# Alternating both directions' buffers over the other tokens' chunks in a gated-attention scan

## The chip, the cores and the metric

The kernel runs on the 8 cores of one Trainium2 chip. Each core computes three chunks of 64 tokens of the result (two cores for the short sequence, six for the long one) and no core talks to another. The time is that of the slowest core in device microseconds (us); three runs of the kernel before gave a median of 1704.87 us, from 1702.33 to 1716.16. Each engine of a core has its own instruction queue and executes it in order: TensorE (PE; its weight loads are PEld), VectorE (DVE), ScalarE (ACT), GpSimd (POOL) and SyncE (SP, which issues transfers). They wait for each other by semaphores.

## What is computed

One encoder layer: a feed-forward half step, a token mixer (gated linear attention, GLA, beside an RWKV-7 recurrence, both in two directions), cross-attention into memory tokens, another half step. The change lies in the scan of the GLA. The reference for one direction, cut to what matters:

```python
b = cumsum(log_a, axis=3)                     # within a chunk of 64 tokens
scores = where(prefix_mask, einsum(q*exp(b - b_ref), k*exp(b_ref - b)), 0)
o_intra = einsum(scores, v)
kv = einsum('bhncd,bhnce->nbhde', k * exp(b_last - b), v)
def step(S, inp):                             # over chunks
    dec, kv_n = inp
    return dec[..., None] * S + kv_n, S
o_inter = einsum(q * exp(b), S_prev)
o = o_intra + o_inter
```

There are 4 heads with 64 key and 128 value features; a chunk's product `kv` is a 64x128 matrix per head, and the state `S` is a decayed sum over all earlier (or, backward, later) chunks.

## The kernel before

**Tokens.** Each core holds 16 chunks: 13 chunks of other tokens (`OTHERS`), ordered so that those before and those after its own tokens are run through as one forward scan each, and 3 own chunks at the end. For the 13, only the state is needed; masks in `place` reset the state between the two scans, and "captures" add the finished state into the forward or the backward state of the own chunks. For the 3 own chunks both directions are scanned at once, as two lanes d = 0 and 1, and answers are computed.

**Buffers.** Nearly all tiles exist twice, one for each lane: `v_now`, `ko_pair` (staged operands), `v_rows`, `kt_pair` (transposed operands), and four banks of PSUM: `TURN` for transpositions, `KV` for products, `S_AT` for scores, `O_AT` for answers. In the kernel before, the 13 other chunks all use lane 0 (`lanes`, L1519); lane 1 is idle until the own chunks.

**One chunk of other tokens.** GpSimd stages: it copies the values to `v_now` (L1549) and writes the masked keys to `ko_pair` (L1550). It may do so once the previous transposition of that lane has read the buffers. TensorE transposes both with the identity into bank `TURN` (four operations, L1577 and L1579, here called the transposition of a chunk). ScalarE copies the bank out to `v_rows` and `kt_pair` (L1639, L1640). TensorE multiplies the two into bank `KV` (L1601, two products, each recorded as two passes: the product of a chunk). VectorE decays the state and adds the bank (L1668, two instructions); after five of the 13 chunks a capture follows (L1652), after the last a second one. TensorE's next product into the bank waits for that update.

**The order on TensorE** is written out by hand, as a loop over chunks s:

```python
# transposition of s (L1570), then
keep_busy(s, 2)                     # L1581, only for s < OTHERS
# scores of s, own chunks only (L1582)
# product of s (L1592), then
keep_busy(s, 2)                     # L1604
# answers of s, own chunks only (L1605)
```

`keep_busy` (L1560) issues filler products of 128x512 elements that nobody reads, into lane 1's `O_AT` bank. They stand in the 13 chunks alone. Ten more open the stage.

**Own chunks.** Per lane and chunk TensorE computes scores (L1589) and answers (L1617, L1618, added in one bank), ScalarE spreads the keys (L1631), VectorE masks queries into `qs_pair` (L1680), writes the causal triangle of the scores into `s_pair` (L1686), adds answers to `o` (L1697) and updates the lane's state (L1703). GpSimd, besides staging, copies queries to `q_now` (L1556).

**Transfers.** SyncE issues two at the start: the constants, for which GpSimd's first staging waits, and the memory tokens for a later stage. None is issued in the loop. The stage lies between two block barriers; the next stage is a layer norm.

Of the kernel before, what the change touches and what calls it, by code (L numbers as in the profile page):

```python
# [17 lines left out]
ALU = mybir.AluOpType  # L18
# [5 lines left out]
P = 128  # L24
# [9 lines left out]
C = 64  # L34
OWN_CHUNKS = 3
T = T_SAMPLE
N_CHUNKS = T // C
OTHERS = N_CHUNKS - OWN_CHUNKS
# [1454 lines left out]
def gla_scan_phase(nc, a, xh, v, k_out, q_in, k_in, q_st, decay, decay_back, place, out, mem):  # L1493

    with ExitStack() as ctx:
# [19 lines left out]
        cleared, captured, passed, out_zeroed = m.sem("cleared"), m.sem("captured"), m.sem("passed"), m.sem("out_zeroed")  # L1516
        block = ctx.enter_context(nc.Block())
        N = N_CHUNKS
        lanes = lambda s: (0,) if s < OTHERS else (0, 1)  # L1519
        chunk = lambda s, d: s if d == 0 else N - 1 - (s - OTHERS)  # L1520
        nth = lambda s, d: s if d == 0 else s - OTHERS
        own = lambda s: s - OTHERS
        at_own = lambda s, d: slice((chunk(s, d) - OTHERS) * C, (chunk(s, d) - OTHERS + 1) * C)

        def keys_at(s, d):
            first = chunk(s, d) * C if d == 0 else T + (chunk(s, d) - OTHERS) * C
            return slice(first, first + C)

        @block.sync
# [28 lines left out]
        @block.tensor  # L1558
        def _(pe):
            def keep_busy(s, count):  # L1560

                if s < OTHERS:
                    for _ in range(count):
                        pe.matmul(bank(1, O_AT), xh[:, 0, 0:P], xh[:, 0, 0:BANK], start=True, stop=True)

            keep_busy(0, 10)
            pe.wait_ge(consts_in, 16)
            for s in range(N):
                for d in lanes(s):  # L1570
                    i = nth(s, d)
                    pe.wait_ge(staged[d], 2 * (i + 1))
                    if i:
                        pe.wait_ge(rows_v[d], i)
                        pe.wait_ge(rows_k[d], i)
                    for p in range(2):
                        pe.transpose(bank(d, TURN)[:, p * P:(p + 1) * P], v_now[d][:, 2 * p:2 * p + 2].rearrange("p a t -> p (a t)"), ident)  # L1577
                    for p in range(2):
                        mm = pe.transpose(bank(d, TURN)[:, (2 + p) * P:(3 + p) * P], ko_pair[d][:, p].rearrange("p a t -> p (a t)"), ident)  # L1579
                    mm.then_inc(turned[d], 1)  # L1580
                keep_busy(s, 2)  # L1581
                if s >= OTHERS:  # L1582
                    for d in range(2):
                        pe.wait_ge(q_staged[d], own(s) + 1)
                        pe.wait_ge(keyed[d], 2 * own(s) + 2)
                        if own(s):
                            pe.wait_ge(masked[d], own(s))
                        for p in range(2):
                            mm = pe.matmul(bank(d, S_AT)[:, p * C:(p + 1) * C], k_pair[d][:, p].rearrange("p a t -> p (a t)"),  # L1589
                                           q_now[d][:, p], start=True, stop=True)  # L1590
                        mm.then_inc(scored[d], 1)
                if s < N - 1:  # L1592
                    for d in lanes(s):
                        i = nth(s, d)
                        pe.wait_ge(rows_v[d], i + 1)
                        pe.wait_ge(rows_k[d], i + 1)
                        if i:

                            pe.wait_ge(updated[d], 2 * i)
                        for p in range(2):  # L1600
                            mm = pe.matmul(bank(d, KV)[:, p * P:(p + 1) * P], kt_pair[d][:, p].rearrange("p a t -> p (a t)"),  # L1601
                                           v_rows[d][:, p], start=True, stop=True)
                        mm.then_inc(taken[d], 1)
                    keep_busy(s, 2)  # L1604
                if s >= OTHERS:  # L1605
                    for d in range(2):
                        pe.wait_ge(masked[d], own(s) + 1)
                        pe.wait_ge(paired[d], own(s) + 1)
                        pe.wait_ge(rows_v[d], nth(s, d) + 1)
                        if own(s):  # L1610
                            pe.wait_ge(added[d], own(s))
                            pe.wait_ge(updated[d], 2 * nth(s, d))
                        else:
                            pe.wait_ge(passed, 1)
                        for p in range(2):
                            o = bank(d, O_AT)[:, p * P:(p + 1) * P]
                            pe.matmul(o, v_rows[d][:, p], s_pair[d][:, p].rearrange("p a t -> p (a t)"), start=True, stop=False)  # L1617
                            mm = pe.matmul(o, state[d][:, p], qs_pair[d][:, p].rearrange("p a t -> p (a t)"), start=False, stop=True)  # L1618
                        mm.then_inc(outed[d], 1)

        @block.scalar
        def _(act):
# [20 lines left out]
        def _(dve):  # L1643
            captures = [0]

            def capture(d, end, j):

                dve.wait_ge(captured, captures[0])
                dve.wait_ge(updated[0], 2 * (j + 1))
                at = PLACE[end][0] + j  # L1650
                captures[0] += 1
                nc.vector.scalar_tensor_tensor(state[d][:], state_other[:], place[:, at:at + 1], state[d][:], ALU.mult, ALU.add).then_inc(captured, 1)  # L1652
# [7 lines left out]
            mask = pair_mask.unsqueeze(1).broadcast_to([P, 2, 2, C])  # L1660
            for s in range(N):
                if s < OTHERS:
                    dve.wait_ge(taken[0], s + 1)
                    if s:
                        dve.wait_ge(updated[0], 2 * s)
                        dve.wait_ge(captured, captures[0])
                    for p in range(2):
                        nc.vector.scalar_tensor_tensor(state_other[:, p], state_other[:, p], decay[:, p, s:s + 1], bank(0, KV)[:, p * P:(p + 1) * P],  # L1668
                                                       ALU.mult, ALU.add).then_inc(updated[0], 1)
                    if s in F_ENDS:  # L1670
                        capture(0, "end_f", s)
                    if s == OTHERS - 1:
                        capture(1, "end_b", s)
                        dve.wait_ge(captured, captures[0])
                        dve.sem_inc(passed, 1)
                    continue
                for d in range(2):
                    if own(s):
                        dve.wait_ge(outed[d], own(s))
                    nc.vector.tensor_tensor(qs_pair[d][:], q_st[:, :, d, at_own(s, d)].unsqueeze(2).broadcast_to([P, 2, 2, C]),  # L1680
                                            mask, ALU.mult).then_inc(paired[d], 1)
                for d in range(2):
                    dve.wait_ge(scored[d], own(s) + 1)
                    causal = consts["causal"][:, 2 * d * C:2 * (d + 1) * C].rearrange("p (a t) -> p a t", t=C).bitcast(U32)
                    for p in range(2):
                        mk = nc.vector.copy_predicated(s_pair[d][:, p], causal,  # L1686
                                                       bank(d, S_AT)[:, p * C:(p + 1) * C].unsqueeze(1).broadcast_to([P, 2, C]))
                    mk.then_inc(masked[d], 1)
                for d in range(2):
                    dve.wait_ge(outed[d], own(s) + 1)  # L1690
                    if own(s):
                        dve.wait_ge(added[0], own(s))
                        dve.wait_ge(added[1], own(s))
                    if d:
                        dve.wait_ge(added[0], own(s) + 1)
                    tokens = at_own(s, d)
                    nc.vector.tensor_tensor(out[:, :, tokens], out[:, :, tokens], bank(d, O_AT)[:, 0:4 * C].rearrange("p (h t) -> p h t", t=C),  # L1697
                                            ALU.add).then_inc(added[d], 1)
                    if s < N - 1:
                        dve.wait_ge(taken[d], nth(s, d) + 1)  # L1700
                        scale = decay[:, :, chunk(s, d)] if d == 0 else decay_back[:, :, chunk(s, d) - OTHERS]
                        for p in range(2):
                            nc.vector.scalar_tensor_tensor(state[d][:, p], state[d][:, p], scale[:, p:p + 1], bank(d, KV)[:, p * P:(p + 1) * P],  # L1703
                                                           ALU.mult, ALU.add).then_inc(updated[d], 1)

class MemoryProjection:
# [14 lines left out]
    def turn(self, k):  # L1722

        if not 0 <= k < self.TURNS:
            return []
        first = sum(self.PER_TURN[i % 3] for i in range(k))
        return [divmod(x, self.GROUPS) for x in range(first, first + self.PER_TURN[k % 3])]
# [1319 lines left out]
```

## Time and profile before

| quantity | value |
|---|---|
| median of three runs | 1704.87 us (1702.33 to 1716.16) |
| profiled execution | 1720.26 us |
| its span, core 7 (the slowest) | 1718.5 us |
| spans of the eight cores | 1689.3 to 1718.5 us |
| mean granted TensorE clock, cores 7, 0, 3 | 0.936, 0.937, 0.958 of full speed |
| busy over the span, core 7 | PE 89%, PEld 78%, DVE 67%, ACT 39%, POOL 10% |
| instructions over the span | PE 12143, DVE 2005, ACT 1234, POOL 269 |
| the scan of the GLA on core 7 | 1057.5 to 1110.2 us |

The profile is one execution, recorded on every core; all rows below are of core 7 unless they say otherwise. A timeline row gives the start in us from the span's beginning, the duration, the engine, the line, the operation and `out<-in`; "xN" at the end are N operations merged, whose duration then runs from the first's start to the last's end; in brackets stands how long the engine had been idle and what released it. Ends of matmuls are modelled and overlap the next one's start, so the pace of TensorE is read from starts. The granted clock is a share of 2.4 GHz. Busy shares of the whole span say little of this stage, which is three per cent of it.

### The profile page before, as it was taken

What the parts mean: (1) busy time and instruction counts of PE and PEld (TensorE: products, weight loads), DVE (VectorE), ACT (ScalarE), POOL (GpSimd) and SP (SyncE); (2) the same over time, 40 slices, a digit from 0 to 9 for tenths busy, and PEclk for the clock granted to TensorE, in tenths of its full rate; (3) what the DMA queues carried; (4) which work ended last, traced back from release to release, by engine and by line L of the source; (5) the groups of instructions that cost most, each with busy time, mean ns of one, the idle gap of its engine ahead of it and who ended that gap; (6) DMA issues with size and microseconds to landing.
All of it is one profiled execution on the core that took longest, in us unless ns stands there. A gap on an engine that the chain in (4) does not pass through costs nothing. (4 is left out here: it accounts for less than half of the span.)

```text
span 1718.5 us, 30509 instructions; the slowest of 8 cores (1689.3 to 1718.5 us)
## 1 busy us (share of the span) xinstructions
PE 1533.1 (89%) x12143; PEld 1332.5 (78%) x12143; DVE 1154.5 (67%) x2005; ACT 673.3 (39%) x1234; POOL 172.3 (10%) x269
## 2 busy tenths in 40 slices
PE   3999999999999999829999798868899877779996
PEld 2788888888888888609888797758888867669996
DVE  8676677777777777695787324447777755367774
ACT  4322223333323323253545242336565453344442
POOL 5300000000000000000000001423324202020000
PEclk9788899999999999959999899989999989789998
DMA  5112112111111201002333410043332052315540
GB/s 162 37 37 74 37 37 74 37 62 50 47 64 37 74 37 50 25 4 81 116 103 111 138 38 31 1 129 121 104 100 59 4 197 98 148 38 221 221 184 19
DMA packets 46992, 137.81 MB, mean 80 GB/s; under 512 B 3714, under 2 KB 24194, under 8 KB 40068
## 3 DMA queue, kind: packets, MB, share of 16 engines
q1 hardware_dynamic: 46852, 135.85, 23.7%
q8 instruction: 99, 1.62, 0.4%
q14 instruction: 41, 0.34, 0.1%
HBM read 124.53 MB, written 11.30 MB: 79 GB/s over the span
## 5 line engine op out<-in xcount | busy, mean ns | idle before, releaser
L413 DVE TENSOR_TENSOR main_acc<-main_acc,ffn_psum 128x512 f32<-128x512 f32 x352 | 229.3, 683 | 67.7 <-PE ffn_psum L249 65.0
L236 PE MATMUL ffn_psum<-x_x_h,ffn_w_h 128*128 128x512 f32 x616 | 248.9, 404 | 27.9 <-DVE x_x_l L417 21.1
L236 PE MATMUL ffn_psum<-x_x_l,ffn_w_h 128*128 128x512 f32 x616 | 247.9, 402 | 0.0
L236 PE MATMUL ffn_psum<-x_x_h,ffn_w_l 128*128 128x512 f32 x616 | 247.7, 402 | 0.0
L236 PEld LDWEIGHTS ffn_psum<-x_x_h,ffn_w_h 128*128 128x128 f32 x616 | 121.2, 197 | 55.7 <-issue 20.2
L249 PE MATMUL ffn_psum<-ffn_hid_h,ffn_wo_h 128*128 128x512 f32 x352 | 140.5, 399 | 2.2 <-DVE ffn_hid_l L453 2.1
L236 PEld LDWEIGHTS ffn_psum<-x_x_h,ffn_w_l 128*128 128x128 f32 x616 | 121.2, 197 | 25.4
L236 PEld LDWEIGHTS ffn_psum<-x_x_l,ffn_w_h 128*128 128x128 f32 x616 | 121.3, 197 | 24.9
L249 PE MATMUL ffn_psum<-ffn_hid_h,ffn_wo_l 128*128 128x512 f32 x352 | 140.4, 399 | 0.0
L249 PE MATMUL ffn_psum<-ffn_hid_l,ffn_wo_h 128*128 128x512 f32 x352 | 140.4, 399 | 0.0
L140 PE MATMUL ffn_psum<-window_x,ffn_wi_h 128*128 128x384 f32 x352 | 103.4, 363 | 8.5 <-DVE ffn_wi_l L2797 8.5
L1031 PE MATMUL rin_psum<-x_xh,rin_w_h 128*128 128x416 f32 (+1 forms) x312 | 82.2, 347 | 24.2 <-DVE rin_w_l L1171 24.2
L141 PE MATMUL ffn_psum<-window_x,ffn_wi_l 128*128 128x192 f32 x352 | 88.8, 252 | 0.0
L1031 PEld LDWEIGHTS rin_psum<-x_xh,rin_w_h 128*128 128x128 f32 x312 | 56.1, 196 | 39.0 <-DVE rin_w_l L1171 25.1
L278 ACT CAST ffn_w_h<-ffn_exact_w_l 128x512 fp32r<-128x512 f32 x66 | 38.8, 618 | 120.6 <-DVE ffn_exact_w_l L395 99.3
L301 ACT ACTIVATE ffn_hid<-ffn_hid 128x512 f32<-128x512 f32 x44 | 27.8, 633 | 141.3 <-DVE ffn_hid L429 71.2
L249 PEld LDWEIGHTS ffn_psum<-ffn_hid_h,ffn_wo_h 128*128 128x128 f32 x352 | 68.3, 194 | 17.2 <-DVE ffn_hid_l L453 2.6
L249 PEld LDWEIGHTS ffn_psum<-ffn_hid_h,ffn_wo_l 128*128 128x128 f32 x352 | 68.4, 194 | 14.2
L249 PEld LDWEIGHTS ffn_psum<-ffn_hid_l,ffn_wo_h 128*128 128x128 f32 x352 | 68.3, 194 | 14.0
L738 POOL TENSOR_SCALAR window_resid<-main_acc,main_vecs 128x192 f32<-128x192 f32 x4 | 4.1, 1041 | 698.4 <-DVE main_acc L633 698.4
L1031 PE MATMUL rin_psum<-x_xl,rin_w_h 128*128 128x416 f32 (+1 forms) x312 | 74.0, 321 | 0.0
L2049 PE MATMUL rws_psum<-rws_br,rws_n_t 64*64 64x64 f32 x1520 | 59.6, 222 | 16.1 <-DVE rws_n_t L2327 10.3
(454 smaller groups left out, 3612.6 us busy)
## 6 DMA issues: line engine op xcount, KB each, us to landing
ffn_raw_in<-ffn_w_in_dram SPq DMA_DIRECT2D x22, 1024.0 KB, 4.8
x_raw<-mix_w_in_dram SPq DMA_DIRECT2D x27, 512.0 KB, 3.8
main_acc<-ffn_w_in_dram SPq DMA_DIRECT2D x12, 1024.0 KB, 6.0
ffn_raw_out<-ffn_w_out_dram SPq DMA_DIRECT2D x22, 512.0 KB, 3.4
window_second<-ffn_w_in_dram SPq DMA_DIRECT2D x10, 1024.0 KB, 6.2
main_acc<-ca_w_kv_dram SPq DMA_DIRECT2D x16, 512.0 KB, 3.9
rws_pack<-pack SPq DMA_DIRECT2D x19, 386.0 KB, 4.7
pack<-rin_pack SPq DMA_DIRECT2D x4, 1544.0 KB, 5.9
```

Source lines behind the costliest of these rows:

```text
L140: pe.matmul(out, w_h[:, cols], x[:, k].rearrange("p h t -> p (h t)"), start=(k == 0), stop=(k == KT - 1), skip_group_check=True)
L141: mm = pe.matmul(out[:, 0:W], w_l[:, cols], x[:, k, 0], start=False, stop=(k == KT - 1), skip_group_check=True)
L236: mm = pe.matmul(out, w[:, i, k * P:(k + 1) * P], x[:, i, k], start=(start and k == 0 and j == 0), stop=(k == HALF_K - 1 and j == 2), skip ...
L249: mm = pe.matmul(ps[:, at:at + HALF_T], w[:, o * P:(o + 1) * P], h[:, c], start=(j == 0), stop=(j == 2))
L278: nc.scalar.copy(w_h[:, i], source(f, i)).then_inc(w_high, 1)
L301: nc.scalar.activation(hid[:, c], hid[:, c], ACT.Silu).then_inc(silued[c], 1)
L413: tt(acc[:, o, cols], acc[:, o, cols], ps[:, at:at + HALF_T], ALU.add).then_inc(added, 1)
L738: nc.gpsimd.tensor_scalar(resid[:, k], acc[:, k, OWN], b_of(k), None, ALU.add).then_inc(resid_kept, 1)
L1031: mm = pe.matmul(slot(n)[:, out:out + tn], w[:, n % SLOTS, k * P:(k + 1) * P], x[:, k, t0:t0 + tn], start=(k == 0 and j == 0), stop=(k == ...
L2049: mm = pe.matmul(left(RL[d])[rows_of(s), q], n_t[d][rows_of(s), q], now_r[rows_of(s), q], start=False, stop=True, skip_group_check=True)
```

## The change

The 13 chunks of other tokens alternate between the lanes: chunk s uses the buffers, banks and semaphores of lane s % 2. `nth` counts the chunks of each lane (7 and 6 of the 13) and so the values that semaphores are waited for. TensorE's loop is taken apart into functions `turn` (transposition), `score`, `take` (product) and `answer`, whose bodies are unchanged, and put in another order: the transposition of chunk s+1 is issued ahead of the product of chunk s, with one filler behind the product, where two stood behind the transposition and two behind the product; in the own chunks the transposition of s+1 is issued between the product and the answer of s. The update on VectorE reads the bank of lane s % 2 and waits for the other lane's previous update, since both write the one `state_other`. GpSimd's and ScalarE's code is unchanged but for what `lanes`, `nth` and `keys_at` give.

```diff
-        lanes = lambda s: (0,) if s < OTHERS else (0, 1)
-        chunk = lambda s, d: s if d == 0 else N - 1 - (s - OTHERS)
-        nth = lambda s, d: s if d == 0 else s - OTHERS
+        lanes = lambda s: (s % 2,) if s < OTHERS else (0, 1)
+        chunk = lambda s, d: s if d == 0 or s < OTHERS else N - 1 - (s - OTHERS)
+        nth = lambda s, d: s // 2 if s < OTHERS else (OTHERS + 1 - d) // 2 + s - OTHERS
...
-            keep_busy(0, 10)
-            pe.wait_ge(consts_in, 16)
-            for s in range(N):
+            def turn(s):
                 for d in lanes(s):
...
-                keep_busy(s, 2)
-                if s >= OTHERS:
...
-                    keep_busy(s, 2)
-                if s >= OTHERS:
...
+            keep_busy(0, 10)
+            pe.wait_ge(consts_in, 16)
+            turn(0)
+            for s in range(OTHERS):
+                turn(s + 1)
+                take(s)
+                keep_busy(s, 1)
+            for s in range(OTHERS, N):
+                score(s)
                 if s < N - 1:
...
+                    take(s)
+                    turn(s + 1)
+                answer(s)
...
-                    dve.wait_ge(taken[0], s + 1)
+                    u = s % 2
+                    dve.wait_ge(taken[u], nth(s, u) + 1)
                     if s:
-                        dve.wait_ge(updated[0], 2 * s)
+                        dve.wait_ge(updated[1 - u], 2 * (nth(s - 1, 1 - u) + 1))
                         dve.wait_ge(captured, captures[0])
                     for p in range(2):
-                        ... bank(0, KV)[:, p * P:(p + 1) * P],
-                                                       ALU.mult, ALU.add).then_inc(updated[0], 1)
+                        ... bank(u, KV)[:, p * P:(p + 1) * P],
+                                                       ALU.mult, ALU.add).then_inc(updated[u], 1)
```

## Rows read from the trace of the kernel before

**Rows 1.** Waits, 1063.2 to 1095.3 us, core 7: who for whom, total, times, longest.

```profile
ACT glas_v_rows L1639 <- PE glas_psum L1579: 30.0, 13, 8.1
...
PEld glas_psum L1601 <- ACT glas_v_rows L1639: 9.4, 13, 0.8
```

**Rows 2.** Timeline, core 7, one step: start, us, engine, line, operation, idle before.

```profile
1073.99 0.38 PE L1577 MATMUL glas_psum<-glas_consts,glas_v_now 128*128 128x128 f32 x2
...
1074.34 0.71 PE L1565 MATMUL glas_psum<-x_xh 128*128 128x512 f32 x2
1074.62 0.37 ACT L1639 COPY glas_v_rows<-glas_psum 128x256 f32<-128x256 f32 x1 [1.72 <-PE glas_psum L1579]
...
1075.37 0.68 PE L1601 MATMUL glas_psum<-glas_v_rows,glas_kt_pair 128*128 128x128 f32 x4 [0.31 <-ACT glas_v_rows L1639]
...
1075.81 0.71 PE L1565 MATMUL glas_psum<-x_xh 128*128 128x512 f32 x2
1076.09 0.60 DVE L1668 SCALAR_TENSOR_TENSOR glas_state_other<-glas_state_other,x_decay,glas_psum 128x128 f32<-128x128 f32 x2 [1.76 <-PE glas_psum L1601]
...
1076.35 0.38 PE L1577 MATMUL glas_psum<-glas_consts,glas_v_now 128*128 128x128 f32 x2
```

**Rows 3.** Timeline, core 7: first staging, the first and last of 13 products.

```profile
1061.96 0.40 POOL L1549 COPY glas_v_now<-x_v 128x256 f32<-128x256 f32 x1 [3.42 <-DMA glas_consts<-consts_dram]
...
1064.71 0.90 PE L1601 MATMUL glas_psum<-glas_v_rows,glas_kt_pair 128*128 128x128 f32 x4 [0.42 <-ACT glas_kt_pair L1640]
...
1094.31 0.68 PE L1601 MATMUL glas_psum<-glas_v_rows,glas_kt_pair 128*128 128x128 f32 x4 [0.31 <-ACT glas_v_rows L1639]
```

**Rows 4.** Timeline, core 7: staging that waits for nothing, and beside VectorE.

```profile
1072.06 0.48 DVE L1652 SCALAR_TENSOR_TENSOR glas_state<-glas_state_other,main_place,glas_state 128x256 f32<-128x256 f32 x1
...
1072.29 0.52 POOL L1549 COPY glas_v_now<-x_v 128x256 f32<-128x256 f32 x1 [1.29 <-PE glas_psum L1579]
...
1093.60 0.40 POOL L1549 COPY glas_v_now<-x_v 128x256 f32<-128x256 f32 x1 [1.29 <-PE glas_psum L1579]
...
1094.62 0.40 POOL L1549 COPY glas_v_now<-x_v 128x256 f32<-128x256 f32 x1
...
1094.97 0.74 POOL L1550 TENSOR_TENSOR glas_ko_pair<-x_k_out,glas_consts 128x256 f32<-128x256 f32 x1
1095.03 0.61 DVE L1668 SCALAR_TENSOR_TENSOR glas_state_other<-glas_state_other,x_decay,glas_psum 128x128 f32<-128x128 f32 x2 [1.76 <-PE glas_psum L1601]
```

**Rows 5.** Stretches, core 7: start:end, us, busy per engine, granted clock, DMA.

```profile
1065.60:1069.00 3.40, 3.40 (x14) 2.46 (x13) 0.62 (x3) 0.65 (x2) 1.08 (x2) 0.58 0.00 0
1069.00:1080.00 11.00, 9.52 (x56) 6.81 (x54) 3.99 (x12) 3.23 (x10) 5.06 (x10) 1.00 0.00 0
...
1098.60:1110.30 11.70, 10.53 (x88) 10.01 (x88) 8.62 (x28) 3.59 (x12) 3.96 (x9) 1.00 0.00 1
```

**Rows 6.** Timeline, core 7: the own chunks.

```profile
1096.33 0.68 POOL L1549 COPY glas_v_now<-x_v 128x256 f32<-128x256 f32 x1
...
1096.90 1.29 DVE L1680 TENSOR_TENSOR glas_qs_pair<-x_q_st,glas_consts 128x256 f32<-128x256 f32 x2
...
1098.41 0.72 POOL L1550 TENSOR_TENSOR glas_ko_pair<-x_k_out,glas_consts 128x256 f32<-128x256 f32 x1
...
1098.65 0.49 PE L1617 MATMUL glas_psum<-glas_s_pair,glas_v_rows 128*128 128x128 f32 x2 [0.45 <-DVE glas_s_pair L1686]
...
1100.54 0.38 PE L1577 MATMUL glas_psum<-glas_consts,glas_v_now 128*128 128x128 f32 x2
...
1100.98 0.38 PE L1577 MATMUL glas_psum<-glas_consts,glas_v_now 128*128 128x128 f32 x2
...
1101.60 1.51 DVE L1680 TENSOR_TENSOR glas_qs_pair<-x_q_st,glas_consts 128x256 f32<-128x256 f32 x2
...
1106.52 0.75 DVE L1680 TENSOR_TENSOR glas_qs_pair<-x_q_st,glas_consts 128x256 f32<-128x256 f32 x2
```

**Rows 7.** The same stretch view, core 0, amid its other chunks.

```profile
1059.00:1075.00 16.00, 14.48 (x75) 10.88 (x74) 4.62 (x15) 3.88 (x12) 6.47 (x12) 0.81 0.00 0
```

More of the change, by code:

```diff
@@ L1525, in keys_at @@
         def keys_at(s, d):
-            first = chunk(s, d) * C if d == 0 else T + (chunk(s, d) - OTHERS) * C
+            first = chunk(s, d) * C if d == 0 or s < OTHERS else T + (chunk(s, d) - OTHERS) * C
             return slice(first, first + C)
@@ L1580, in _ @@
                     mm.then_inc(turned[d], 1)
-                keep_busy(s, 2)
-                if s >= OTHERS:
[L1583 to L1591, printed above, removed]
@@ L1592, in _ @@
-                if s < N - 1:
[L1593 to L1603, printed above, removed]
-                    keep_busy(s, 2)
@@ L1605, in _, with score @@
-                if s >= OTHERS:
[L1606 to L1619, printed above, removed]
+            def score(s):
+                for d in range(2):
+                    pe.wait_ge(q_staged[d], own(s) + 1)
+                    pe.wait_ge(keyed[d], 2 * own(s) + 2)
+                    if own(s):
+                        pe.wait_ge(masked[d], own(s))
+                    for p in range(2):
+                        mm = pe.matmul(bank(d, S_AT)[:, p * C:(p + 1) * C], k_pair[d][:, p].rearrange("p a t -> p (a t)"),
+                                       q_now[d][:, p], start=True, stop=True)
+                    mm.then_inc(scored[d], 1)
@@ new lines, in take @@
+            def take(s):
+                for d in lanes(s):
+                    i = nth(s, d)
+                    pe.wait_ge(rows_v[d], i + 1)
+                    pe.wait_ge(rows_k[d], i + 1)
+                    if i:
+                        pe.wait_ge(updated[d], 2 * i)
+                    for p in range(2):
+                        mm = pe.matmul(bank(d, KV)[:, p * P:(p + 1) * P], kt_pair[d][:, p].rearrange("p a t -> p (a t)"),
+                                       v_rows[d][:, p], start=True, stop=True)
+                    mm.then_inc(taken[d], 1)
@@ new lines, in answer @@
+            def answer(s):
+                for d in range(2):
+                    pe.wait_ge(masked[d], own(s) + 1)
+                    pe.wait_ge(paired[d], own(s) + 1)
+                    pe.wait_ge(rows_v[d], nth(s, d) + 1)
+                    if own(s):
+                        pe.wait_ge(added[d], own(s))
+                        pe.wait_ge(updated[d], 2 * nth(s, d))
+                    else:
+                        pe.wait_ge(passed, 1)
+                    for p in range(2):
+                        o = bank(d, O_AT)[:, p * P:(p + 1) * P]
+                        pe.matmul(o, v_rows[d][:, p], s_pair[d][:, p].rearrange("p a t -> p (a t)"), start=True, stop=False)
+                        mm = pe.matmul(o, state[d][:, p], qs_pair[d][:, p].rearrange("p a t -> p (a t)"), start=False, stop=True)
+                    mm.then_inc(outed[d], 1)
@@ L1648, in capture @@
                 dve.wait_ge(captured, captures[0])
-                dve.wait_ge(updated[0], 2 * (j + 1))
+                dve.wait_ge(updated[j % 2], 2 * (nth(j, j % 2) + 1))
                 at = PLACE[end][0] + j
@@ L1662, in _ @@
                 if s < OTHERS:
-                    dve.wait_ge(taken[0], s + 1)
+                    u = s % 2
+                    dve.wait_ge(taken[u], nth(s, u) + 1)
                     if s:
-                        dve.wait_ge(updated[0], 2 * s)
+                        dve.wait_ge(updated[1 - u], 2 * (nth(s - 1, 1 - u) + 1))
                         dve.wait_ge(captured, captures[0])
                     for p in range(2):
-                        nc.vector.scalar_tensor_tensor(state_other[:, p], state_other[:, p], decay[:, p, s:s + 1], bank(0, KV)[:, p * P:(p + 1) * P],
-                                                       ALU.mult, ALU.add).then_inc(updated[0], 1)
+                        nc.vector.scalar_tensor_tensor(state_other[:, p], state_other[:, p], decay[:, p, s:s + 1], bank(u, KV)[:, p * P:(p + 1) * P],
+                                                       ALU.mult, ALU.add).then_inc(updated[u], 1)
                     if s in F_ENDS:
```

## The prediction

> **What bounds the kernel now.** I read the page first for the stage's place: the scan of the gated attention (`gla_scan_phase`) stands alone between two block barriers, so what it loses or wins goes into the span one to one. Nothing behind it was already under way beside it. The only large transfer in it, the memory tokens, lands near its start. Then I read the waits of the 13 chunks of other tokens. TensorE's product waits 13 times, 9.4 us in all, for ScalarE's copies of the very chunk that was just transposed, and ScalarE in turn waits 13 times, 30.0 us in all, for that transposition [rows 1]. That is a ring through two engines, once per chunk. The timeline of one step shows the ring in full [rows 2]: transposition at 1073.99, ScalarE starts at 1074.62, the product at 1075.37, two filler products at 1075.81, the next transposition at 1076.35. One turn is 2.36 us, and the reader should see that the two fillers at 1074.34 lie in the shadow of ScalarE, while the two at 1075.81 stand on the ring itself. The first and the last of the 13 products start at 1064.71 and 1094.31 [rows 3]: 29.60 us for twelve steps, 2.47 on the mean. The excess over 2.36 lies in the first two steps, where the granted clock is 0.58 on the mean of 3.40 us, which is a mix of the 2.4 and 1.2 GHz levels; afterwards it is 1.00 [rows 5].
>
> **The change, part by part.**
>
> *The order on TensorE.* With two sets of buffers and banks, the transposition of chunk s+1 is issued ahead of the product of chunk s. Between a transposition and its own product there now stand the preceding product, one filler and the following transposition. Their prices: the product 0.44 (1075.37 to 1075.81), two fillers 0.54 (1075.81 to 1076.35), so 0.27 for one [rows 2]; a transposition 0.35 (1073.99 to 1074.34) [rows 2] or 0.44 (1100.54 to 1100.98, one lane after the other) [rows 6]. I take 0.44, since there a wait for another engine's copy follows on it, as it will here. So the product comes 0.44+0.44+0.27+0.44 = 1.59 us after its transposition began. It needed 1.38 (1073.99 to 1075.37) [rows 2]. The copies are thus ready 0.21 us early, and the ring no longer sets the pace.
>
> *The pace that is left.* TensorE's own work per step is 0.44+0.44+0.27 = 1.15 us. ScalarE's two copies need 0.75 per chunk (1074.62 to 1075.37) [rows 2]. GpSimd stages a chunk in 1.02 us when it waits for nothing (1093.60 to 1094.62, the one place in the trace where a second lane's buffer is free) [rows 4]; all four of its later wake-ups are now given two steps ahead. VectorE's update costs 0.60 [rows 2] and no longer delays anybody, since the bank it frees is wanted two steps later. Step taken: 1.15. Bounds: below it GpSimd's 1.02; above it, if the single filler keeps the whole 0.54 of the pair, 0.44+0.44+0.54 = 1.42.
>
> *GpSimd beside VectorE.* The two will now overlap in every step. The row at 1094.97 shows a staging product of 0.74 us that runs entirely beside the state update at 1095.03 [rows 4]; in the free case, at 1098.41, it is 0.72 [rows 6], so I cost this overlap at nothing. Beside the capture at 1072.06 the staging copy took 0.52 instead of 0.40 [rows 4]; five captures at 0.12 are 0.6 us, covered by the 0.13 that GpSimd has to spare in each of twelve steps. The Trainium skill (SBUF — State Buffer, section SBUF: two separate sides) says that GpSimd and a VectorE instruction with two SBUF inputs exclude each other for a whole instruction. By that rule the state update, which has one tensor in PSUM, is harmless, and the trace agrees with its 0.74; each of the five captures could hold GpSimd for its whole 0.48, 2.4 us, of which some 0.9 would stay uncovered. The measured 0.12 goes into my sum.
>
> *The start.* The product of chunk 0 now stands behind the transposition of chunk 1. GpSimd begins at 1061.96 [rows 3], stages chunk 1 without waiting 1.02 later, and so is done 2.1 us after that start, 1064.1; with the transposition TensorE is at about 1064.6. Product 0 started at 1064.71. Costed at nothing.
>
> *The slow clock at the start.* In 3.40 us at 0.58, 2.86 us were at half speed. I take the same stretch for after; steps that TensorE paces then lose half of it, 1.43 us. Bounds: 0 and 1.43 doubled if it lasts twice as long.
>
> *The last step.* Two lanes of chunk 13 are transposed ahead of product 12, one more than in other steps: 0.44.
>
> Sum of this loop: 12 x 1.15 + 0.44 + 1.43 = 15.67 against 29.60, a gain of 13.9 us.
>
> *The own chunks.* VectorE's chain sets the time there: captures, masking of queries, the triangle, the answer [rows 6]. The transposition of the next chunk moves ahead of the answer. It adds a wait: TensorE's answers to chunk 13 stand behind the staging of chunk 14. In the trace that staging takes 2.80 us (1096.33 to 1099.13) and begins 2.02 after product 12, since GpSimd waited for the transposition of chunk 13; the latter now precedes product 12, so only the two query copies lie between (1095.71, the end of the row at 1094.97, to 1096.33 [rows 4, 6], 0.62) and the staging begins at about +0.1, ends at +2.9 and its transpositions end at +3.8, while the answer begins at +4.34 (1094.31 to 1098.65) [rows 3, 6]. So 0.5 us to spare, price nothing. In return GpSimd's staging leaves the stretch where VectorE masks queries: that pair took 1.51 us beside GpSimd and 0.75 without it [rows 6]. I take one such pair, -0.76; bounds 0 and -1.3, when the first pair (1.29) loses its neighbour as well.
>
> Total: -13.9 - 0.76 = -14.7 us. The profiled execution lasts 1720.26 us (its span 1718.5), 0.9% above the median of the runs, and would become 1705.6; from the median 1704.87 it is **1690.2 us**, -0.86%.
>
> **Rivals.**
>
> *Everything fits better.* GpSimd's floor of 1.02 sets the pace and no slow stretch appears: 12 x 1.02 + 0.44 = 12.7, a gain of 16.9, with the own chunks 17.7: 1687.2. For it speaks that TensorE has fewer gaps, against it that TensorE's sum of 1.15 is above that floor.
>
> *The cores run at 0.81.* Core 0 shows a granted clock of 0.81 through its whole loop [rows 7], between the two levels, where core 7 shows 1.00. Should core 7 fall to it because its TensorE is now nearly always occupied, TensorE's 1.15 become 1.42: 12 x 1.42 + 0.5 + 1.43 = 19.0, a gain of 10.6, and with 0.6 lost on the answers (three times a lane's 0.94, half of 1098.65 to 1100.54 [rows 6], by 0.23) and 0.76 won 10.8: 1694.1. The Trainium skill (TensorE: Matmul & The Clock Gate, section Seeing it yourself) describes a current limit that takes a die to 13/16 when several of its cores multiply densely; core 0's 0.81 agrees with it, and this change makes the stage denser. Bubbles of the same size on a full clock (the 1.42 above) give the same time.
>
> *Nothing overlaps.* If the copies are late after all (0.21 us is little) or a lane's buffers tie the steps, the step stays at 2.36 and the time at 1705. Against it: every buffer in the ring has two copies.
>
> *Slower: the clock falls.* With one filler in place of four per chunk, TensorE could be granted 1.2 GHz through the stage. The loop would then take 12 x 2.30 + 0.88 = 28.5, only 1.1 below 29.6, and the own chunks, where TensorE is busy 10.53 of 11.70 us at clock 1.00 [rows 5] and no filler stands in either kernel, would need up to 21.1, +9.4: 1713. It decides when the granted clock of the loop is under about 0.6 beyond its first 4 us. Against it: the fillers that go leave less idle time than there was, not more, for 9.52 of 11.00 us busy [rows 5] become nearly all.
>
> **How the numbers follow.** Forecast 0.64, everything fits better 0.13, clock 0.81 or bubbles 0.14, nothing overlaps 0.05, slower 0.04. The forecast's own bounds run from about 1687 to 1694. The runs before lie from 1702.33 to 1716.16 around 1704.87, and that scatter stays: 2.5 below the lowest case, some 7 above the highest give 1684 to 1701; the last two rivals lie outside. One per cent, about what a measurement of this kernel can tell from no change, is 17.0 us, so the line is at 1687.8. Faster by more than that: the first rival and a tenth of the forecast, 0.20. Slower by over 1% needs the clock's fall and more: 0.03. Within: 0.77.
>
> **What would show it.** In the loop: products 1.1 to 1.2 us apart; the wait of TensorE for ScalarE gone; GpSimd nearly without idle time; first product near where it was relative to GpSimd's start. In the own chunks: the pair of query masks of chunk 14 at about 0.75, answers 4 to 5 us apart. Wrong I am if the step is above 1.45, if GpSimd's copies stretch beside every update, if TensorE waits for GpSimd in front of the answer to chunk 13, or if the granted clock of the loop differs from 1.00 after its start.

## The result and the profile after

The changed kernel takes **1703.33 us**, median of 20 runs (1684.52 to 1850.0). The kernel before, run 20 times as well, now stands at 1717.78 us, where three runs had given 1704.87. The ratio is **0.9907** (95% interval 0.9880 to 0.9934; disturbed runs are left out of it, so it is not quite the quotient of the two medians): 0.93% less, or 16.0 us, 11 to 21 by the interval. The forecast was -14.7 us, which lies inside, and 1690.2 us with a range of 1684 to 1701, which does not hold 1703.33. The gain came out near the forecast, and the time was still missed. Both halves need an account.

The cores' view of the profiled execution (span and mean granted clock of each core) shows the second half at once:

```profile
core 0: 1679.2 us, clock 0.956
...
core 2: 1704.1 us, clock 0.937
core 3: 1693.7 us, clock 0.938
```

To see the change itself, cores with equal granted clock must be compared, so the rows below are of core 0, which runs the stage at 1.00 as core 7 did before.

The first two rows are of the view of waits during the loop of core 0 (who for whom, total us, times, longest), which answers to [rows 1]; the third is the stretch view of the loop (busy time of PE, PEld, DVE, ACT, POOL, then granted clock), the fourth the same on core 2, which answer to [rows 5, 7]:

```profile
PEld glas_psum L1575 <- POOL glas_ko_pair L1550: 2.0, 3, 0.8
...
POOL glas_v_now L1549 <- PE glas_psum L1577: 1.1, 1, 1.1
```

```profile
1041.50:1054.00 12.50, 12.50 (x102) 11.69 (x101) 8.86 (x26) 7.14 (x22) 11.51 (x21) 1.00 0.00 1
```

```profile
1058.00:1070.70 12.70, 12.70 (x88) 11.82 (x88) 7.99 (x24) 6.10 (x19) 10.14 (x18) 0.81 0.00 1
```

TensorE's wait for ScalarE's copies, 9.4 us before, is gone from the list. TensorE is busy for all 12.50 us of the stretch, where it was busy 9.52 of 11.00 in a stretch of [rows 5]. The clock is 1.00 on core 0 and 0.81 on core 2, both levels that the kernel before showed on one core or another.

The timeline of the loop on core 0 answers to [rows 2, 3, 4]:

```profile
1041.56 0.68 PE L1600 MATMUL glas_psum<-glas_v_rows,glas_kt_pair 128*128 128x128 f32 x4
...
1042.32 0.38 PE L1575 MATMUL glas_psum<-glas_consts,glas_v_now 128*128 128x128 f32 x2
...
1042.76 0.61 PE L1600 MATMUL glas_psum<-glas_v_rows,glas_kt_pair 128*128 128x128 f32 x4
1042.96 0.37 ACT L1652 COPY glas_v_rows<-glas_psum 128x256 f32<-128x256 f32 x1 [0.64 <-PE glas_psum L1577]
...
1043.12 0.48 PE L1565 MATMUL glas_psum<-x_xh 128*128 128x512 f32 x1
...
1043.41 0.60 DVE L1682 SCALAR_TENSOR_TENSOR glas_state_other<-glas_state_other,x_decay,glas_psum 128x128 f32<-128x128 f32 x2 [0.40 <-PE glas_psum L1600]
1043.44 0.38 PE L1575 MATMUL glas_psum<-glas_consts,glas_v_now 128*128 128x128 f32 x2
...
1043.88 0.61 PE L1600 MATMUL glas_psum<-glas_v_rows,glas_kt_pair 128*128 128x128 f32 x4
...
1045.23 0.40 POOL L1549 COPY glas_v_now<-x_v 128x256 f32<-128x256 f32 x1
1045.23 0.67 DVE L1665 SCALAR_TENSOR_TENSOR glas_state<-glas_state_other,main_place,glas_state 128x256 f32<-128x256 f32 x1
...
1045.59 0.90 POOL L1550 TENSOR_TENSOR glas_ko_pair<-x_k_out,glas_consts 128x256 f32<-128x256 f32 x1
...
1053.95 0.61 PE L1600 MATMUL glas_psum<-glas_v_rows,glas_kt_pair 128*128 128x128 f32 x4
...
1054.18 0.40 POOL L1549 COPY glas_v_now<-x_v 128x256 f32<-128x256 f32 x1 [1.06 <-PE glas_psum L1577]
...
1055.32 0.44 PE L1575 MATMUL glas_psum<-glas_consts,glas_v_now 128*128 128x128 f32 x2 [0.53 <-POOL glas_ko_pair L1550]
...
1056.34 0.44 PE L1575 MATMUL glas_psum<-glas_consts,glas_v_now 128*128 128x128 f32 x2 [0.37 <-POOL glas_ko_pair L1550]
...
1056.83 0.61 PE L1600 MATMUL glas_psum<-glas_v_rows,glas_kt_pair 128*128 128x128 f32 x4
```

One step reads from 1042.76 to 1043.88: product, one filler at 1043.12, the transposition of the next but one at 1043.44, the next product. **1.12 us in place of 2.36.** VectorE's update at 1043.41 follows the product and nobody waits for it. The rows at 1045.23 and 1045.59 show a capture beside GpSimd: the capture takes 0.67 us, not 0.48, and the staging product 0.90, not 0.72. TensorE does not notice. The last five rows hold what the prediction did not see. GpSimd stands idle 1.06 us before 1054.18, TensorE waits 0.53 for it at 1055.32 and 0.37 at 1056.34, and the last step, 1053.95 to 1056.83, lasts 2.88 us. From the first product (1041.56) to the last it is 15.27 us, 28.4 on a core of the kernel before without a slow start and 29.6 on core 7.

The own chunks on core 0 answer to [rows 6]:

```profile
1058.19 1.42 DVE L1665 SCALAR_TENSOR_TENSOR glas_state<-glas_state_other,main_place,glas_state 128x256 f32<-128x256 f32 x2
...
1059.75 0.96 DVE L1694 TENSOR_TENSOR glas_qs_pair<-x_q_st,glas_consts 128x256 f32<-128x256 f32 x2
...
1061.18 0.49 PE L1616 MATMUL glas_psum<-glas_s_pair,glas_v_rows 128*128 128x128 f32 x2 [0.79 <-DVE glas_s_pair L1700]
...
1064.12 0.85 DVE L1694 TENSOR_TENSOR glas_qs_pair<-x_q_st,glas_consts 128x256 f32<-128x256 f32 x2
...
1064.89 0.88 DVE L1700 COPY_PREDICATED glas_s_pair<-glas_consts,glas_psum 128x128 f32<-128x128 uint32 x4
...
1065.31 0.38 PE L1575 MATMUL glas_psum<-glas_consts,glas_v_now 128*128 128x128 f32 x2
...
1065.74 0.39 PE L1616 MATMUL glas_psum<-glas_s_pair,glas_v_rows 128*128 128x128 f32 x2
...
1071.89 0.42 DVE L1711 TENSOR_TENSOR window_o<-window_o,glas_psum 128x256 f32<-128x256 f32 x1 [0.47 <-PE glas_psum L1617]
```

The pairs of query masks take 0.96 and 0.85 us (1.29 and 1.51 before), but the two captures take 1.42. From the last product to the end of the last addition (1071.89 + 0.42) it is 15.48 us; before, 15.9.

A table sums up what was read in this way on cores at granted clock 1.00. The step is the median distance of products; the loop goes from the first to the last product, without a slow start; "own" from there to the end of the last addition.

| kernel | step | last step | loop | own |
|---|---|---|---|---|
| before | 2.37 | 2.37 | 28.4 | 15.9 |
| changed | 1.12 | 2.88 | 15.25 | 15.5 |
| both lanes, old order | 2.37 | 2.36 | 28.45 | 15.9 |
| new order, one lane | 1.96 | 2.89 | 24.45 | 15.5 |
| before, two fillers fewer | 1.90 | 1.90 | 23.6 | 15.9 |
| changed, two fillers | 1.35 | 2.89 | 17.8 | 15.3 |
| changed, no filler | 1.03 | 2.88 | 14.7 | 15.45 |
| changed, lane 1 first | 1.12 | 1.95 | 14.3 | 15.5 |
| changed, own order of before | 1.12 | 2.89 | 15.25 | 15.75 |
| lane 1 first, chunk 15 later | 1.12 | 1.95 | 14.3 | 15.25 |

### The profile page after: what moved, and what is told of

It reads as the page before. It is cut to its first block and busy times, and to the rows that moved or that the text cites. A ratio compares the mean times of both kernels' runs of the same rounds, so it can differ in the third digit from the quotient of the medians.

```text
span 1704.1 us, 30431 instructions; the slowest of 8 cores (1672.8 to 1704.1 us)
## 1 busy us (share of the span) xinstructions
PE 1518.3 (89%) x12104; PEld 1327.0 (78%) x12104; DVE 1152.9 (68%) x2005; ACT 673.6 (40%) x1234; POOL 170.9 (10%) x269
## 5 line engine op out<-in xcount | busy, mean ns | idle before, releaser
L236 PE MATMUL ffn_psum<-x_x_h,ffn_w_h 128*128 128x512 f32 x616 | 243.5, 395 | 30.1 <-DVE x_x_l L417 21.0
L236 PE MATMUL ffn_psum<-x_x_l,ffn_w_h 128*128 128x512 f32 x616 | 242.5, 394 | 0.0
L236 PE MATMUL ffn_psum<-x_x_h,ffn_w_l 128*128 128x512 f32 x616 | 242.2, 393 | 0.0
L236 PEld LDWEIGHTS ffn_psum<-x_x_h,ffn_w_h 128*128 128x128 f32 x616 | 117.4, 191 | 57.4 <-issue 23.3
L236 PEld LDWEIGHTS ffn_psum<-x_x_h,ffn_w_l 128*128 128x128 f32 x616 | 117.4, 191 | 24.7
L236 PEld LDWEIGHTS ffn_psum<-x_x_l,ffn_w_h 128*128 128x128 f32 x616 | 117.5, 191 | 24.2
L249 PEld LDWEIGHTS ffn_psum<-ffn_hid_l,ffn_wo_h 128*128 128x128 f32 x352 | 66.1, 188 | 13.6
L140 PEld LDWEIGHTS ffn_psum<-window_x,ffn_wi_h 128*128 128x128 f32 x352 | 67.4, 191 | 8.7 <-DVE ffn_wi_l L2811 8.7
```

The source lines that it names most:

```text
L140: pe.matmul(out, w_h[:, cols], x[:, k].rearrange("p h t -> p (h t)"), start=(k == 0), stop=(k == KT - 1), skip_group_check=True)
L236: mm = pe.matmul(out, w[:, i, k * P:(k + 1) * P], x[:, i, k], start=(start and k == 0 and j == 0), stop=(k == HALF_K - 1 and j == 2), skip ...
L249: mm = pe.matmul(ps[:, at:at + HALF_T], w[:, o * P:(o + 1) * P], h[:, c], start=(j == 0), stop=(j == 2))
```

## The experiments

**Theory A** is that of the prediction: a ring through TensorE and ScalarE set the pace, with two fillers on it, and lanes and order are needed together to break it. Rivals: the two fillers do not stand on the ring, or TensorE's clock falls without them (B); the second set of buffers alone frees the engines (C).

**Both lanes, old order.**

```diff
-            turn(0)
             for s in range(OTHERS):
-                turn(s + 1)
+                turn(s)
+                keep_busy(s, 2)
                 take(s)
-                keep_busy(s, 1)
+                keep_busy(s, 2)
```

(and in the own chunks the transposition of s at the head.)

> Both lanes' buffers for the 13 other chunks, but TensorE's order of before: transposition of s, two fillers, product of s, two fillers. Theory A (the ring product - two fillers - next transposition - ScalarE's copies - product sets the pace and only the order breaks it): products stay 2.36 us apart on a core at granted clock 1.00, and the first to the last product takes 28.3 to 29.6 us, as before. Rival C (the single set of buffers tied the engines, and a second set alone frees them): products 1.1 to 1.4 us apart.

Two successive products in its timeline, core 0:

```profile
1055.39 0.68 PE L1600 MATMUL glas_psum<-glas_v_rows,glas_kt_pair 128*128 128x128 f32 x4 [0.31 <-ACT glas_v_rows L1652]
...
1057.76 0.68 PE L1600 MATMUL glas_psum<-glas_v_rows,glas_kt_pair 128*128 128x128 f32 x4 [0.33 <-ACT glas_v_rows L1652]
```

2.37 us, and TensorE still waits for ScalarE. On the cores at 0.81 the step is 2.63, as on core 0 before. The second set of buffers alone, with all four fillers in place, is worth nothing: C falls.

**New order, one lane.** `lanes`, `nth` and the waits of the update are those of before; TensorE's loop is the changed one.

> The new order on TensorE (transposition of s+1 ahead of the product of s, one filler), but all 13 other chunks on lane 0. Theory A: a transposition must wait until ScalarE has emptied the one bank (1.38 us after the last transposition began), and ScalarE may only refill the one set of rows behind the product, so two engines alternate still: 0.44 transposition, 0.44 product, 0.28 until the product is known, 0.75 for the copies, 1.9 to 2.0 us from product to product, some 5 us less than before over the loop. Rival C: 2.36, as the buffers are tied. If the order alone did it: 1.15.

```profile
1057.11 0.41 PE L1575 MATMUL glas_psum<-glas_consts,glas_v_now 128*128 128x128 f32 x2 [0.65 <-ACT glas_kt_pair L1653]
...
1057.58 0.61 PE L1600 MATMUL glas_psum<-glas_v_rows,glas_kt_pair 128*128 128x128 f32 x4
...
1059.54 0.61 PE L1600 MATMUL glas_psum<-glas_v_rows,glas_kt_pair 128*128 128x128 f32 x4
```

Here the bracket has moved: the transposition waits 0.65 us for ScalarE to empty the one bank, then the product follows at once. 1.96 us per step, inside 1.9 to 2.0, and 4 of the 13 us of the loop. This loop also has fewer fillers than the one before, and the next run shows that the old order without two of them does as well (step 1.90, loop 23.6 us, here 24.45): on one lane the new order by itself wins nothing that the fillers would not give.

**Two fillers fewer, nothing else.**

```diff
                         mm.then_inc(taken[d], 1)
-                    keep_busy(s, 2)
```

> The kernel before without the two fillers behind each product; the two behind the transposition stay; one lane, old order. Theory A: the removed fillers stood on the ring, so the step falls by their 0.54 to 1.82 us and the loop by about 6.5 us, leaving the other 7 us of the change to lanes and order. Rival B (the fillers were not on the ring, or TensorE's clock falls without them): 2.3 us or more, or a granted clock below 0.9 in the loop beyond its first 4 us.

The rows are of core 3:

```profile
1059.24 0.68 PE L1601 MATMUL glas_psum<-glas_v_rows,glas_kt_pair 128*128 128x128 f32 x4 [0.32 <-ACT glas_v_rows L1638]
...
1059.76 0.38 PE L1577 MATMUL glas_psum<-glas_consts,glas_v_now 128*128 128x128 f32 x2
...
1060.67 0.48 DVE L1651 SCALAR_TENSOR_TENSOR glas_state<-glas_state_other,main_place,glas_state 128x256 f32<-128x256 f32 x1
1060.78 0.96 POOL L1550 TENSOR_TENSOR glas_ko_pair<-x_k_out,glas_consts 128x256 f32<-128x256 f32 x1
...
1061.14 0.68 PE L1601 MATMUL glas_psum<-glas_v_rows,glas_kt_pair 128*128 128x128 f32 x4 [0.31 <-ACT glas_kt_pair L1639]
...
1061.80 0.44 PE L1577 MATMUL glas_psum<-glas_consts,glas_v_now 128*128 128x128 f32 x2
```

1.90 us per step, not 1.82, and a loop shorter by 4.8 us, not by about 6.5: the product at 1059.24 keeps 0.52 us until the transposition at 1059.76 when no filler stands between, not the 0.44 that I had read with a filler behind it. So the two fillers cost the ring 0.46, not 0.54. After a capture GpSimd is late (its staging product takes 0.96 beside the capture at 1060.67) and the transposition comes 0.66 after the product, a step of 2.09: a second ring, GpSimd and the transposition, lies just behind the first. The granted clock of the loop beyond its start stayed at 1.00 on all eight cores. So B falls on both counts, but the fillers carry more than a third of the loop's gain: 4.8 of 13.15 us were to be had by taking two of them out. The other 8.3 us need lanes and order together, as far as was tried; both lanes in the old order without the two fillers were not run.

**Two fillers per step in the changed kernel** (`keep_busy(s, 2)`).

> The changed kernel with two fillers per step in place of one. Theory A (TensorE's own work paces the changed loop): each filler costs its full 0.22 to 0.27 us, so the step goes from 1.12 to 1.34 to 1.39 us at granted clock 1.00. Rival (GpSimd's staging of 1.02 us or the copies of ScalarE pace it): 1.12 still.

```profile
1049.83 0.61 PE L1600 MATMUL glas_psum<-glas_v_rows,glas_kt_pair 128*128 128x128 f32 x4
...
1051.18 0.61 PE L1600 MATMUL glas_psum<-glas_v_rows,glas_kt_pair 128*128 128x128 f32 x4
```

1.35 us: the filler costs 0.23, in full. TensorE's own work paces the changed loop.

**No filler in the changed kernel** (`keep_busy(s, 1)` taken out).

> The changed kernel without the one filler per step. Theory A: TensorE's own step falls to 0.88, so GpSimd's staging of 1.02 to 1.05 us paces the loop, with 0.2 more in the steps beside a capture; median step 1.02 to 1.10, gain about 0.7 us over the loop. Rival E (the fillers hold the clock): the granted clock of the loop beyond its first 4 us falls below 0.9 on cores that are not at 0.81, and steps go to 1.8 or more.

The stretch view of the middle of its loop on core 0:

```profile
1046.00:1053.00 7.00, 6.70 (x54) 5.86 (x53) 5.63 (x17) 3.88 (x12) 6.32 (x12) 1.00 0.01 2
```

The granted clock stays at 1.00 and the median step is 1.03, and GpSimd's stagings follow each other without a gap (three in a row begin at 1045.65, 1046.68 and 1047.70), so its floor of 1.02 is real; E falls for this stage. Steps beside a capture take 1.20 to 1.28, some 0.2 more. Only 0.55 us are gained over the loop.

**Lane 1 first.** Theory D: chunk 12 and the first lane of chunk 13 both fall on lane 0.

```diff
-        lanes = lambda s: (s % 2,) if s < OTHERS else (0, 1)
+        lanes = lambda s: ((s + 1) % 2,) if s < OTHERS else (0, 1)
-        nth = ... (OTHERS + 1 - d) // 2 + s - OTHERS
+        nth = ... (OTHERS + d) // 2 + s - OTHERS
```

(and the lane in the update and the capture likewise.)

> The changed kernel, but the other chunks begin on lane 1, so the last of the 13 (chunk 12) is on lane 1 and chunk 13, which needs both lanes, finds lane 0 free. Theory D (in the changed kernel GpSimd stands still before staging chunk 13, since chunk 12 and chunk 13 follow each other on lane 0): the last of the twelve steps falls from 2.88 to about 1.85 us at granted clock 1.00 (only the second lane's staging still waits for the transposition of chunk 12), the other steps stay at 1.12, the loop at 1.00 without a slow start goes from 15.25 to about 14.2. Rival (the last step is long only because of the second transposition and the query copies): 2.88 still.

```profile
1055.49 0.61 PE L1600 MATMUL glas_psum<-glas_v_rows,glas_kt_pair 128*128 128x128 f32 x4
...
1056.96 0.44 PE L1575 MATMUL glas_psum<-glas_consts,glas_v_now 128*128 128x128 f32 x2 [0.19 <-POOL glas_ko_pair L1550]
...
1057.45 0.61 PE L1600 MATMUL glas_psum<-glas_v_rows,glas_kt_pair 128*128 128x128 f32 x4
```

The last step is 1.95 us, close to the 1.85 expected, and only the second lane's transposition still waits (0.19). D holds: 0.93 us of the 1.76 that the last step has over the others came from this order of lanes.

**The own chunks in the order of before.** The loop stays changed.

> The changed kernel with TensorE's order of before in the own chunks (transposition of s at the head of chunk s, behind the answer to s-1); the loop unchanged. Theory F (moving the transposition ahead pulls GpSimd's staging off the query masks, which is the gain of the own chunks): from product 12 to the end 15.9 us as before, against 15.5 in the changed kernel, and at 0.81 17.3 as before. Rival G (the transposition ahead of the answer to chunk 14 delays that answer by 0.3 us, more at a lower clock, and nothing is won): 15.2 or less at 1.00, 17.0 or less at 0.81.

The two pairs of query masks that follow a staging, core 3:

```profile
1060.86 0.76 DVE L1695 TENSOR_TENSOR glas_qs_pair<-x_q_st,glas_consts 128x256 f32<-128x256 f32 x2
...
1065.03 1.51 DVE L1695 TENSOR_TENSOR glas_qs_pair<-x_q_st,glas_consts 128x256 f32<-128x256 f32 x2
```

The pair of chunk 14 is back at 1.51 us, as in [rows 6], and "own" is 15.75, by F 15.9, by G 15.2 or less. So moving the transposition ahead wins 0.26 us, and the other 0.19 of the gain in "own" comes with the changed loop. But G is not empty: in the rows of the changed kernel's own chunks above, the triangle of chunk 14 begins at 1064.89 and the answer only at 1065.74, right behind the transposition of chunk 15: 0.85 us, where it was 0.54 before (1103.04 to 1103.58 on core 7).

**Both repairs.**

```diff
                 if s < N - 1:
                     take(s)
+                if s == OTHERS:
                     turn(s + 1)
                 answer(s)
+                if s == OTHERS + 1:
+                    turn(s + 1)
```

with lane 1 first.

> Both repairs: lane 1 first, and the transposition of chunk 15 behind the answer to chunk 14 (that of chunk 14 stays ahead of the answer to chunk 13). Theory D and G together: last step 1.85, product 12 to the end 15.2 at 1.00, about 1.3 us less than the changed kernel on each core, 0.08% and not to be told from it by whole times; ratio to the kernel before about 0.990. On the whole times: in every run of either kernel the span of a pair of cores stands at one of some levels, near the shortest where the mean granted clock is 0.95 and some 15 us longer for a pair at 0.94; if the prediction missed by its base alone, cores at the same level differ by 14 to 16 us between the kernels.

```profile
1065.05 0.88 DVE L1703 COPY_PREDICATED glas_s_pair<-glas_consts,glas_psum 128x128 f32<-128x128 uint32 x4
...
1065.59 0.49 PE L1616 MATMUL glas_psum<-glas_s_pair,glas_v_rows 128*128 128x128 f32 x2 [0.40 <-DVE glas_s_pair L1703]
```

The answer to chunk 14 now begins 0.54 after its triangle, "own" is 15.25 us and the last step 1.95: together 1.2 us less than the changed kernel on cores without a slow start. Its time is 1687.31 us, 0.9881 of the kernel before (0.9839 to 0.9922). Whole times cannot show a difference of 1.2 us here; the traces do.

**Where the base went.** Each run lists span and mean granted clock of every core, so cores can be sorted by the clock of their pair. Medians over the 13 runs of the kernel before and the 20 of the changed one whose cores are listed; the few cores below 0.915 are left out:

| pair's mean granted clock | before, us (cores) | changed, us (cores) | difference |
|---|---|---|---|
| 0.945 and more | 1694.8 (86) | 1679.2 (102) | -15.6 |
| 0.930 to 0.945 | 1713.8 (8) | 1695.65 (46) | -18.2 |
| 0.915 to 0.930 | 1728.2 (2) | 1713.0 (6) | -15.2 |

At equal level the kernels differ by 15 to 18 us, the lower two rows by few cores. One level costs 14 to 19 us, as much as the change wins. Runs in which all eight cores stood at 0.95 gave 1703.5 us before (median of 8, 1701.94 to 1707.2) and 1688.1 changed (median of 4: 1684.52, 1687.61, 1689.34, 1688.53). The eight are all from the chip of the last four kernels; on that chip the kernel with both repairs stands at 1687.2 in the five of its six runs without a lower pair, 16.3 below. In the traces a level is one stretch of some 150 to 200 us in which a pair stands near 0.81: cores 6 and 7 of the profiled execution before between about 50 and 200 us, cores 0 and 1 there between 950 and 1150. It falls on different pairs from run to run, in either kernel; the chip that ran the last four kernels hardly showed it, that of the first four in most runs.

## Why the gain came near the forecast and the time did not

**The ring** was read rightly: lanes alone 2.37, the new order with its fewer fillers on one lane 1.96, both 1.12. Of the loop's 13.15 us the two fillers on the ring are worth 4.8 by themselves.

**The pace.** I took 1.15 us for TensorE's work per step; it is 1.12 at 1.00 and 1.33 on the cores at 0.81, where the rival had 1.42. Between starts the product keeps 0.36 (0.44 taken), the filler 0.32 (0.27 taken) and the transposition 0.44, so two errors cancel in part; a second filler adds 0.23. That TensorE and not GpSimd sets this pace is shown by the runs with two fillers and with none.

**GpSimd beside VectorE.** Beside the update the staging product takes 0.73, as forecast. Beside a capture both suffer by about 0.2, where I had 0.12 for GpSimd alone; hidden in the changed loop, as argued, and visible once the filler is gone. The Trainium skill (SBUF — State Buffer, section SBUF: two separate sides) has GpSimd or a VectorE instruction with two SBUF inputs stand still for a whole instruction of the other. That an instruction with an operand in PSUM does no harm agrees with the 0.73; of the full 0.48 per capture the staging rows in the loops show at most 0.25 (0.96 for 0.72 in the run without two fillers).

**The slow start.** It is not a constant: 1.2 to 1.6 us over the loop on some cores, nothing on others, in either kernel. I charged 1.43 to the changed loop, and the loop of core 7, with a slow start of its own, stood on the other side, so most of it cancels.

**The last step failed.** The sentence that GpSimd's wake-ups "are now given two steps ahead" is wrong where the loop meets the own chunks: with 13 chunks, chunk 12 and chunk 13 follow each other on lane 0. I gave this step 0.44 more than the others; it has 1.76. Lane 1 first takes back 0.93 of the missing 1.32.

**The own chunks were mis-sized**: -0.76 forecast, -0.45 measured. The masks won 0.33 and 0.66, the captures, which stood in no term, lost 0.4 as GpSimd's staging moved beside them, and the transposition of chunk 15 holds the answer to chunk 14 up by 0.31. For chunk 14's transposition the half microsecond to spare was there: TensorE waits for the triangle before 1061.18. One reading was off without effect: GpSimd's staging at 1096.33 [rows 6] shows no wait; it came straight behind the query copies, not behind the transposition of chunk 13.

At 1.00 the stage from the first staging to the last addition went from 47.1 to 33.5 us without a slow start: **-13.6 us where the sum said -14.7.** What the whole times show beyond that, -15.6 at equal level, lies within their interval, and the stretches before and after the stage differ by several us from core to core; I cannot place it.

**The base failed, and with it the range.** I subtracted from 1704.87, the median of three runs, and let only some 7 us of scatter stand above the highest case. By their times (their cores are not listed) the three runs were of two kinds: two near 1703, as a run with all cores at 0.95 gives, and one at 1716, the kind that the profiled execution belonged to (1720.26, core 7 at 0.936). The second kind is the common one: the 20 runs have their median at 1717.78, and from there the same -14.7 us would have given 1703.1. The sign stood in the prediction's own numbers, the profiled execution 0.9% above the median and clocks of 0.936 beside 0.958 in one execution, and I read it as scatter. Against the runs of the kind that I had subtracted from, 1690.2 stands beside 1688.1. That the profiled executions, 1720.26 and 1705.95, also differ by 14.3 us is luck: in the one the pair of the slowest core lost its time early in the kernel, in the other in and around this stage.

## What to carry to other kernels

Where a ring through two engines paces a loop, look first for work on it that can simply go: two fillers were more than a third of the gain here. A second set of buffers did nothing until the order on the engine that closes the ring let it work one step ahead; try the two together, and look at the seam where the loop's alternation meets what follows it. A forecast of a whole time needs the level of the slowest core first: sort the cores of the profiled execution by granted clock, and let the range reach over the distance between levels when three runs do not tell which is the usual one.

## What the hardware showed that was not expected

On cores at 0.81 three of four needed 17.8 to 18.1 us for the own chunks, 17.3 before. The stretch view and the first answer to chunk 15 on core 2:

```profile
1086.00:1091.70 5.70, 4.16 (x20) 3.72 (x19) 2.73 (x10) 0.22 (x1) 0.00 (x0) 0.63 0.00 0
...
1087.57 0.71 PE L1616 MATMUL glas_psum<-glas_s_pair,glas_v_rows 128*128 128x128 f32 x2 [1.11 <-DVE glas_s_pair L1700]
```

The granted clock falls to 0.50, the 1.2 GHz level, for some 3 us behind a wait of TensorE of 1.11 us, which stands there now that the transposition of chunk 15 has moved ahead. The wait is not enough by itself: core 6 has the same 1.11 us, keeps 0.81 and needs 16.8 us, less than before. What tips the others was not tried.
